# A two-layer encoder on eight cores: layer 1's own-row products in fp32 with whole operands, and two rings of landing slots

## The chip, the cores and the metric

The kernel runs on the 8 cores of one Trainium2 chip, in two dies (cores 0 to 3 and 4 to 7). Every core runs the same program on its own data. The metric is the device time of the slowest core, in microseconds (us). Engines are named as in the profile: PE (TensorE), DVE (VectorE), ACT (ScalarE), POOL (GpSimd), SP (SyncE, which only issues DMAs here).

## The reference

Two streams (512 and 256 tokens of 1024 columns) pass a trunk of two layers with the same weights. For each stream and layer l:

```
h = rms_norm(x, g_mix);    q,k,v = split(h @ w_in[l])           # 1024 x 2304
x += concat(rms_norm(window_attention), rms_norm(dilated_mixture)) @ w_out[l]
h = rms_norm(x, g_cross);  x += softmax((h @ w_cq[l]) k_mem) v_mem @ w_co[l]   # k_mem, v_mem from rms_norm(mem) @ w_ckv[l]
h = rms_norm(x, g_ffn);    g,u = split(h @ w_gu[l])             # 1024 x 5632
x += (gelu(conv3(g)) * u) @ w_down[l]                           # 2816 x 1024
return rms_norm(x, g_final)
```

All of it is fp32. Attention A has 8 query heads and 2 key heads in a window of 128 tokens, B has 8 heads with dilated windows, the cross-attention X has 4 heads over 256 memory rows.

## The kernel before

Five cores share the first stream, three the second. In layer 0 each core computes all 512 rows of its stream; in layer 1 it computes keys and values of all rows, but queries, output projections, cross-attention and feed-forward only for its own block of at most 128 rows (`OWN`). The trunk is one list of work items (class `Plan`), and each engine walks this one list in order and does its part of each item, so the list is the order of every engine. The stages of layer 1 in their order: keys and values (`qkv`), own-row queries (`q1` with chunk 0 and 1), attention, output projection (`lin` with outa, outb) among keys of the memory (`memk`), cross query (`q1` chunk 2), cross-attention, its output projection (coa, cob), feed-forward (`gu1`, `down1`).

**Three terms.** PE works on fp32r operands, which carry fewer bits than fp32. So each fp32 operand is split into a high part (a cast) and a low part (whole minus high), and a product is three matmuls, high by high, high by low, low by high (`acts_first`, L1043). Each 128x1024 tile of weights therefore costs ACT a cast (`w_hi`, L789) and DVE or POOL a subtraction (`w_lo`, L786); `split_engines` (L492) names the engine: in layer 1 POOL for tiles of keys, values and memory, DVE for all others. Activations are turned (transposed) by PE into a bank of PSUM, and split the same way: ACT L1407 or L1409, DVE L1619 or L1621.

**The weights' way.** There are 216 tiles (0 to 215), from 108 on of layer 1. SP fetches them in order into a ring of 4 landing slots, which grows to 8 when the residual rows `X` are no longer needed (L984; a slot is free once its tile's low part is made). Split tiles lie in a ring of 4 slots, which grows to 8 after the attention. `Plan` puts the two items `part` of a tile (high, low) right after the tile whose slot it takes was used up, and past the growth not earlier than `SPLIT_AHEAD` = 7 tiles ahead of its own use. PE takes a tile with both parts made (`weight_slot`, L1036) and tells by `w_freed` that it is used up.

**Own-row products of layer 1.** Six groups: q1 0, q1 1 and q1 2 (8 products each, 4 tiles each), outa and outb (8 products, 4 tiles each), coa and cob (4 products, 2 tiles each): 48 products of 128x128 by 128x512 on 24 tiles. The feed-forward has 66 tiles (150 to 215), of which each holds products of 1024 columns by three.

The turned rows for q1 0 and q1 1 lie in `PL` (hi, lo), the others in `regions`; the summed products are taken out of PSUM by DVE (`add`, L1720 and L1722; `rotate`, L1542 and L1543, whose second half are two additions of POOL, L995 and L996).

## Time and profile before

| | us |
|---|---|
| median of 3 runs (lowest, highest) | 1093.95 (1092.2, 1095.48) |
| profiled execution, its own time | 1094.44 |
| its span on the slowest core, 7 | 1092.7 |
| spans of cores 0 to 7 | 1088.3, 1091.5, 1089.6, 1089.6, 1090.6, 1083.9, 1092.4, 1092.7 |
| busy on core 7: PE, PEld, DVE, ACT, POOL | 1012.3, 867.8, 636.3, 498.5, 324.0 |

The span runs from the first to the last instruction of a core; the time of the execution has some 2 us more around it. PE is the matmuls, PEld the loads of their stationary operand, which overlap them. Numbers such as L1032 are lines of the kernel above; L1032 is the helper that issues every matmul and L1106 the transposes, so groups are told apart by the tensors that they name.

### The profile page before, as it was taken

The numbers are of one execution on the slowest core, as the hardware profiler recorded it, in microseconds if no ns is written. First come the engines' busy times: TensorE is split into PE (matmuls) and PEld (weight loads), VectorE is DVE, ScalarE is ACT, GpSimd is POOL, SyncE is SP. The second block draws the span as 40 slices with busy tenths as digits, with TensorE's granted clock in tenths as the row PEclk, the third lists the DMA queues.
The fourth block names the chain that finished last, engine by engine and source line by source line (L and its number), as shares of the span: only waits on it lengthen the run. The fifth ranks groups of instructions, "written<-read, shape, count | busy, mean of one in ns | idle before, by whom it ended". The sixth has DMA issues, their size and how long they took to land. (4 is left out here: it accounts for less than half of the span.)

```text
span 1092.7 us, 15810 instructions; the slowest of 8 cores (1083.9 to 1092.7 us)
## 1 busy us (share of the span) xinstructions
PE 1012.3 (93%) x5728; PEld 867.8 (79%) x5728; DVE 636.3 (58%) x1205; ACT 498.5 (46%) x937; POOL 324.0 (30%) x170
## 2 busy tenths in 40 slices
PE   5999999898999999999999999999989688789995
PEld 5898999678888788888888888887978587568884
DVE  4457666575546667561256513615545668568995
ACT  4256756566455442322232312225446565456763
POOL 1443123014433235444444444443134011000000
PEclk9999999999999999999999999999989898678887
DMA  7411111212332123332333232322553037458991
GB/s 227 156 59 59 40 40 39 78 39 76 93 103 78 59 77 97 96 99 97 98 93 102 92 104 90 107 89 75 194 157 95 20 101 222 139 169 249 306 312 45
DMA packets 33915, 122.08 MB, mean 112 GB/s; under 512 B 3760, under 2 KB 3888, under 8 KB 33712
## 3 DMA queue, kind: packets, MB, share of 16 engines
q1 hardware_dynamic: 31968, 114.83, 33.7%
q10 hardware_dynamic: 1872, 6.24, 1.8%
q8 instruction: 48, 0.79, 0.3%
q14 instruction: 27, 0.22, 0.1%
HBM read 120.53 MB, written 0.52 MB: 111 GB/s over the span
## 5 line engine op out<-in xcount | busy, mean ns | idle before, releaser
L786 POOL TENSOR_TENSOR w_lo<-w_landed_tile,w_hi 128x1024 fp32r<-128x1024 f32 x113 | 272.8, 2416 | 453.1 <-ACT w_hi L789 426.4
L1032 PE MATMUL ps<-w_hi,x_turned 128*128 128x256 f32 (+1 forms) x1152 | 266.7, 315 | 14.9 <-DVE x_turned L1621 9.3
L1032 PE MATMUL ps<-x_turned,w_hi 128*128 128x512 f32 (+1 forms) x784 | 240.8, 389 | 0.3 <-DVE x_turned L1621 0.3
L789 ACT CAST w_hi<-w_landed_tile 128x1024 fp32r<-128x1024 f32 x140 | 146.2, 1050 | 186.5 <-PE ps L1032 186.3
L1032 PEld LDWEIGHTS ps<-w_hi,x_turned 128*128 128x128 f32 x1152 | 196.7, 197 | 25.4 <-issue 18.1
L1032 PE MATMUL ps<-w_hi,regions 128*128 128x512 f32 (+1 forms) x588 | 187.8, 396 | 2.0 <-DVE regions L1619 2.0
L1032 PE MATMUL ps<-w_lo,x_turned 128*128 128x256 f32 (+1 forms) x576 | 176.8, 307 | 0.0
L1032 PEld LDWEIGHTS ps<-x_turned,w_hi 128*128 128x128 f32 x784 | 146.0, 188 | 29.9 <-DVE x_turned L1621 0.8
L1032 PE MATMUL ps<-x_turned,w_lo 128*128 128x512 f32 (+1 forms) x392 | 152.0, 388 | 0.0
L1032 PEld LDWEIGHTS ps<-w_hi,regions 128*128 128x128 f32 x588 | 114.9, 199 | 24.3 <-issue 2.8
L1032 PEld LDWEIGHTS ps<-w_lo,x_turned 128*128 128x128 f32 x576 | 113.5, 197 | 2.9 <-issue 0.2
L1032 PE MATMUL ps<-w_lo,regions 128*128 128x512 f32 (+1 forms) x294 | 115.7, 394 | 0.0
L1032 PE MATMUL ps<-regions 128*128 128x512 f32 (+4 forms) x546 | 110.9, 399 | 4.3 <-DVE regions L1621 2.5
L1032 PEld LDWEIGHTS ps<-regions 128*128 128x128 f32 (+1 forms) x546 | 79.1, 205 | 21.5 <-issue 4.0
L1032 PEld LDWEIGHTS ps<-x_turned,w_lo 128*128 128x128 f32 x392 | 73.8, 188 | 15.2
L1722 DVE TENSOR_TENSOR x_residual<-ps,x_residual 128x512 f32<-128x512 f32 x40 | 27.6, 689 | 87.2 <-PE ps L1032 86.9
L1407 ACT CAST probs_turned<-ps 128x512 fp32r<-128x512 f32 (+2 forms) x100 | 46.0, 495 | 56.7 <-PE ps L1106 56.5
L1032 PEld LDWEIGHTS ps<-w_lo,regions 128*128 128x128 f32 x294 | 58.5, 199 | 10.3
L1446 ACT ACTIVATE probs<-probs,minus_maxima 128x512 f32<-128x512 f32 (+2 forms) x100 | 62.6, 633 | 8.6 <-DVE minus_maxima L1675 8.4
L1621 DVE SCALAR_TENSOR_TENSOR x_turned<-ps,eye_gains_sinks_valid,x_turned 128x512 fp32r<-128x512 f32 (+1 forms) x56 | 34.1, 633 | 54.7 <-ACT x_turned L1409 54.6
L1106 PE MATMUL ps<-eye_gains_sinks_valid,probs 128*128 128x128 f32 x320 | 50.0, 287 | 5.2 <-DVE regions L1621 2.8
L1750 DVE SCALAR_TENSOR_TENSOR attention_out<-attention_out,masks_conv_pick 128x511 f32<-128x511 f32 x22 | 54.1, 2459 | 0.8
(146 smaller groups left out, 1317.8 us busy)
## 6 DMA issues: line engine op xcount, KB each, us to landing
w_landed_tile<-weights_dram SPq DMA_DIRECT2D x164, 512.0 KB, 3.7
x_residual<-weights_dram SPq DMA_DIRECT2D x52, 512.0 KB, 5.2
masks_conv_pick<-later_dram ACTq DMA_DIRECT2D x1, 1560.0 KB, 6.7
x_residual<-x_in_dram ACTq DMA_DIRECT2D x4, 256.0 KB, 7.6
x_residual<-x_in_dram SPq DMA_DIRECT2D x4, 256.0 KB, 6.6
scratch<-mem_in_dram ACTq DMA_DIRECT2D x2, 512.0 KB, 6.5
attention_out<-mem_in_dram ACTq DMA_DIRECT2D x2, 512.0 KB, 6.0
masks_conv_pick<-masks_own_dram ACTq DMA_DIRECT2D x1, 512.0 KB, 3.6
```

The costliest lines, as they stand in the source:

```text
L786: ins = eng.tensor_tensor(lo, src, hi.bitcast(F32), ALU.subtract)
L789: ins = eng.copy(hi, src) if plan.engines[i][0] == "act" else eng.tensor_copy(hi, src)
L1032: ins = pe.matmul(dst, lhsT, rhs, start=start, stop=stop, skip_group_check=True)
L1106: ins = pe.transpose(PS[:, t_bank(it), i * P:(i + 1) * P], s, EYE[:, :])
L1407: ins = nc.scalar.copy(hi, src)
L1446: nc.scalar.activation(p, p, ACT.Exp, bias=NB[:, col:col + 1], scale=-1.0, accum_out=DEN[:, col:col + 1]).then_inc(exp_done, 1)
L1621: ins = nc.vector.scalar_tensor_tensor(lo, src, gain, hi.bitcast(F32), ALU.mult, ALU.subtract)
L1722: nc.vector.tensor_tensor(x, bank, x, ALU.add).then_inc(added, 1)
L1750: settle([nc.vector.scalar_tensor_tensor(dst[:, 1:end], src[:, 0:end - 1], tap(n, 0), dst[:, 1:end], ALU.mult, ALU.add) for dst, src, n, e ...
```

## The change

The 48 own-row products of layer 1 outside the feed-forward become single fp32 matmuls of whole operands. Their 24 tiles (`direct`) are not split: PE reads them from where they landed. Their turned activations are written once, by one DVE instruction with the gains (or, for ox, one ACT copy), into `xt_whole`. Landing slots are now two rings: 4 whole slots in `X` for direct tiles, which PE frees, and for split tiles 4 slots in `W_IN` and, after the last rotation of keys, 3 more in the masks' and the scratch tensor. SP still fetches all tiles in one order. In `Plan` the ring of split tiles counts split tiles only, and a `part` that follows a direct tile stands no earlier than 3 tiles (`LANDING_TAKES`) after the direct tile whose slot was reused last.

```diff
@@ constants
+IN_MORE, W_MORE, WHOLE_SLOTS = 3, 4, 4
+LANDING_TAKES = 3
+DIRECT = ("w_in", "w_out", "w_cq", "w_co")
...
+def direct(tile):
+    return tile[0] == 1 and tile[1] in DIRECT and not (tile[1] == "w_in" and tile[3] == 4)
@@ class Plan
+    def before_landing(self, i):
+        if i in self.whole_index:
+            n = self.whole_index[i] - WHOLE_SLOTS
+            return self.whole_tiles[n] if n >= 0 else None
+        s = before_in_ring(self.split_index[i], IN_SLOTS, IN_MORE, self.grow_in)
+        return None if s is None else self.split_tiles[s]
...
+        after, soonest, used_up = {}, 0, 0
         for i in range(len(self.tiles)):
-            last = before_in_ring(i, W_SLOTS, self.grow_w)
+            if direct(self.tiles[i]):
+                if self.whole_index[i] >= WHOLE_SLOTS:
+                    used_up = self.whole_tiles[self.whole_index[i] - WHOLE_SLOTS]
+                continue
+            s = self.split_index[i]
+            last = self.before_split(i)
             if last is None:
-                last = "attention done" if i >= W_SLOTS else "start"
-            elif i >= self.grow_w + W_SLOTS:
-                last = max(last, i - SPLIT_AHEAD)
+                last = sum(ends_tile(it) for it in attended) if s >= W_SLOTS else "start"
+            elif s >= self.grow_w + W_MORE:
+                last = max(last, self.split_tiles[s - SPLIT_AHEAD])
+            if s >= W_SLOTS:
+                soonest = last = max(last, soonest, used_up + LANDING_TAKES if used_up else 0)
@@ SP
+                before = plan.before_landing(i)
+                if before is not None and direct(plan.tiles[before]):
+                    sp.wait_ge(w_freed, before + 1)
+                elif before is not None:
                     sp.wait_ge(*made(before, 1))
@@ PE: weight_slot, q1 (lin alike)
+                if direct(plan.tiles[i]):
+                    pe.wait_ge(*landed_tile(i)[1:])
+                    return landed_tile(i)[0]
...
-                    ins = acts_first(PS[:, dense_bank(("rawq", l, c)), :], [a[:, k, :] for a in (xt_own if c == 2 else xt_mix)],
-                                     slot, slice((k % 2) * 512, (k % 2) * 512 + 512), k == 0, k == KD - 1)
+                    ins = mm(PS[:, dense_bank(("rawq", l, c)), :], xt_whole[:, k, :],
+                             slot[:, (k % 2) * 512:(k % 2) * 512 + 512], k == 0, k == KD - 1)
@@ ACT, turn
+                    if turned_whole(l, what) and what != "ox":
+                        act.wait_ge(hi_done, number[it] - 1)
+                        act.sem_inc(hi_done, 1)
+                        return
...
+                    if what == "ox" and l:
+                        at = OX_FIRST + it[3]
+                        nc.scalar.copy(xt_whole[:, at:at + 2, :], PS[:, t_bank(it), 0:2 * P]
+                                       .rearrange("p (k n) -> p k n", k=2)).then_inc(hi_done, 1)
+                        return
@@ DVE, turn
+                    if turned_whole(l, what) and what != "ox":
...
+                        nc.vector.tensor_tensor(xt_whole[:, k:k + 4, :], PS[:, t_bank(it), :].rearrange("p (k n) -> p k n", k=4),
+                                                GC[:, col:col + 4].unsqueeze(2).broadcast_to([P, 4, P]),
+                                                ALU.mult).then_inc(lo_done, 1)
```

How the rows move on two engines. In these listings a row is an instruction with its line, its tensors and its shape, and "x2" stands for so many in a row. The first place is DVE between the scaling of the memory rows (L1602, now L1666) and the rotation of the first query chunk (L1542, now L1606, into probs); L1642 (L1714) takes values out of a bank that PE waits for. Before:

```order
L786 TENSOR_TENSOR w_lo<-x_residual,w_hi 128x1024
L1602 TENSOR_SCALAR attention_out<-attention_out,rstd 128x1024 x2
L786 TENSOR_TENSOR w_lo<-x_residual,w_hi 128x1024 x2
L786 TENSOR_TENSOR w_lo<-w_landed_tile,w_hi 128x1024 x2
L1642 SCALAR_TENSOR_TENSOR regions<-ps,rstd,regions 128x4x64 x2
L1542 TENSOR_TENSOR probs<-ps,rope_tables_times_rstd 128x512
L1543 TENSOR_TENSOR probs<-ps,rope_tables_times_rstd 128x512
```

and now:

```order
L1666 TENSOR_SCALAR attention_out<-attention_out,rstd 128x1024 x2
L1714 SCALAR_TENSOR_TENSOR regions<-ps,rstd,regions 128x4x64 x2
L1606 TENSOR_TENSOR probs<-ps,rope_tables_times_rstd 128x512
L1607 TENSOR_TENSOR probs<-ps,rope_tables_times_rstd 128x512
L1691 TENSOR_TENSOR regions<-ps,regions 128x512
```

The five subtractions of weights are gone from this place. The second place is DVE from the last normalisation of the cross-attention (L1703, now L1775) to the turn of the rows for the feed-forward (L1621, now L1693); L1722 (L1794) adds the products of cob. Before:

```order
L1703 TENSOR_TENSOR attention_out<-attention_out,reciprocals 128x256
L1619 TENSOR_TENSOR regions<-ps,regions 128x256
L786 TENSOR_TENSOR w_lo<-w_landed_tile,w_hi 128x1024
L1722 TENSOR_TENSOR x_residual_own<-ps,x_residual_own 128x512
L786 TENSOR_TENSOR w_lo<-w_landed_tile,w_hi 128x1024
L1722 TENSOR_TENSOR x_residual_own<-ps,x_residual_own 128x512
L1621 SCALAR_TENSOR_TENSOR regions<-ps,eye_gains_sinks_valid,regions 128x128 x4
```

and now:

```order
L1775 TENSOR_TENSOR attention_out<-attention_out,reciprocals 128x256
L827 TENSOR_TENSOR regions<-w_landed_tile,regions 128x1024 x3
L827 TENSOR_TENSOR regions<-masks_conv_pick,regions 128x1024
L827 TENSOR_TENSOR w_lo<-scratch,w_hi 128x1024 x2
L827 TENSOR_TENSOR w_lo<-w_landed_tile,w_hi 128x1024
L1794 TENSOR_TENSOR x_residual_own<-ps,x_residual_own 128x512 x2
L1693 SCALAR_TENSOR_TENSOR regions<-ps,eye_gains_sinks_valid,regions 128x128 x4
```

The subtractions of tiles 150 to 156, the first seven of the feed-forward, now stand together between the normalisation and the two additions.

## Rows read from the trace of the kernel before

**Rows 1.** The cores: span, mean granted TensorE clock.
```profile
core 5: 1083.9 us, clock 0.982
...
core 7: 1092.7 us, clock 0.949
```

**Rows 2.** Windows, core 7 (stretch: us, busy of PE, PEld, DVE, ACT, POOL, clock, DMA).
```profile
800.00:810.00 10.00, 7.48 (x43) 7.51 (x44) 3.57 (x6) 0.00 (x0) 1.42 (x2) 0.66 0.63 203
905.00:915.00 10.00, 8.30 (x46) 7.84 (x47) 7.39 (x24) 4.96 (x10) 0.00 (x0) 0.82 0.75 227
936.00:965.00 29.00, 19.31 (x69) 14.93 (x70) 15.04 (x34) 11.08 (x28) 0.00 (x0) 0.63 0.40 120
1000.00:1060.00 60.00, 59.76 (x239) 49.10 (x238) 55.30 (x77) 41.31 (x48) 0.00 (x0) 0.81 0.99 307
```

**Rows 3.** Windows, core 0, the same columns.
```profile
1000.00:1060.00 60.00, 53.73 (x250) 42.16 (x250) 55.52 (x78) 40.48 (x48) 0.00 (x0) 1.00 0.93 307
```

**Rows 4.** Tile masks_conv_pick, 700 to 830 us: count, ns min/median/max, first and last start.
```profile
L1032 PE MATMUL ps<-x_residual,masks_conv_pick x16: 590/592/592, 758.5 to 764.9; 128*128 128x512 f32 x16
```

**Rows 5.** Timeline, PE, core 7 (start us, us, instructions): two triples of 128x512.
```profile
793.82 0.61 PE L1032 MATMUL ps<-w_hi,probs_turned_low 128*128 128x512 f32 x2
794.50 0.61 PE L1032 MATMUL ps<-w_hi,probs_turned_low 128*128 128x512 f32 x2
```

**Rows 6.** Timeline, PE, core 7: what waited, with idle time and releaser in brackets.
```profile
785.72 0.63 PE L1106 MATMUL ps<-eye_gains_sinks_valid,scratch 128*128 128x128 f32 x4 [1.45 <-POOL scratch L996]
...
802.52 0.55 PE L1032 MATMUL ps<-w_hi,x_turned 128*128 128x256 f32 x1 [3.25 <-DVE regions L1642]
...
822.55 0.36 PE L1032 MATMUL ps<-w_hi,x_turned 128*128 128x256 f32 x1 [0.76 <-POOL w_lo L786]
...
885.12 0.66 PE L1106 MATMUL ps<-eye_gains_sinks_valid,probs 128*128 128x128 f32 x4 [1.52 <-DVE regions L1621]
...
898.85 0.63 PE L1106 MATMUL ps<-eye_gains_sinks_valid,heads_out 128*128 128x128 f32 x4 [1.74 <-ACT heads_out L1439]
...
906.70 1.04 PE L1106 MATMUL ps<-eye_gains_sinks_valid,attention_out 128*128 128x128 f32 x4 [4.45 <-DVE attention_out L1703]
...
917.45 0.72 PE L1106 MATMUL ps<-eye_gains_sinks_valid,x_residual_own 128*128 128x128 f32 x4 [0.61 <-DVE x_residual_own L1720]
...
938.72 0.68 PE L1032 MATMUL ps<-x_turned 128*128 128x256 f32 x3 [1.09 <-DVE minus_maxima L1675]
```

**Rows 7.** Page, part 5: an addition of a sum in PSUM to the residual rows.
```profile
L1722 DVE TENSOR_TENSOR x_residual<-ps,x_residual 128x512 f32<-128x512 f32 x40 | 27.6, 689 | 87.2 <-PE ps L1032 86.9
```

**Rows 8.** Groups by line and form, core 7 (xcount, busy us, mean ns).
```profile
L789 ACT CAST w_hi<-x_residual 128x1024 fp32r<-128x1024 f32 x16 | 16.7, 1054 | 8.3 <-PE ps L1032 8.3
...
L786 POOL TENSOR_TENSOR w_lo<-x_residual,w_hi 128x1024 fp32r<-128x1024 f32 x6 | 14.7, 2462 | 10.8 <-ACT w_hi L789 10.8
...
L786 DVE TENSOR_TENSOR w_lo<-x_residual,w_hi 128x1024 fp32r<-128x1024 f32 x16 | 19.2, 1222 | 3.9 <-ACT w_hi L789 3.2 <-PE ps L1032 0.5 <-DVEq L1785 0.2
```

**Rows 9.** Timeline, POOL, core 7: first half of a rotation.
```profile
822.38 0.76 POOL L995 TENSOR_TENSOR probs<-probs 128x256 f32<-128x256 f32 x1
```

**Rows 10.** Timeline, PE, core 7, from the last turn of cross-attention to the feed-forward.
```profile
954.70 0.66 PE L1106 MATMUL ps<-eye_gains_sinks_valid,attention_out 128*128 128x128 f32 x2 [1.88 <-DVE attention_out L1703]
...
956.37 0.76 PE L1032 MATMUL ps<-w_hi,regions 128*128 128x512 f32 x1 [1.01 <-DVE regions L1619]
...
961.53 0.69 PE L1106 MATMUL ps<-eye_gains_sinks_valid,x_residual_own 128*128 128x128 f32 x4
...
964.71 1.57 PE L1032 MATMUL ps<-regions 128*128 128x512 f32 x3 [2.48 <-DVE regions L1621]
```

**Rows 11.** Timeline, PE, core 7: the last turn of the feed-forward.
```profile
1072.13 0.66 PE L1106 MATMUL ps<-eye_gains_sinks_valid,attention_out 128*128 128x128 f32 x2 [4.24 <-ACT attention_out L1488]
```

**Rows 12.** Timeline, PE, core 0: first product and last turn of its feed-forward.
```profile
960.60 0.68 PE L1032 MATMUL ps<-regions 128*128 128x512 f32 x1 [2.48 <-DVE regions L1621]
...
1067.85 0.66 PE L1106 MATMUL ps<-eye_gains_sinks_valid,attention_out 128*128 128x128 f32 x2 [5.63 <-ACT attention_out L1488]
```

More of the change, by code:

```diff
@@ L475, in down_bank, with ring, before_in_ring, turned_whole @@
     return 0 if (what, c) == (f"down{len(GROUPS) - 1}", 1) else DOWN_BANK
-def ring(i, slots, grow):
+def ring(i, slots, more, grow):
     if i < grow:
         return i % slots
-    return slots + i - grow if i < grow + slots else ring(i - 2 * slots, slots, grow)
-def before_in_ring(i, slots, grow):
-    if grow <= i < grow + slots or i < slots:
-        return None
-    return i - slots if i < grow else i - 2 * slots
+    return slots + i - grow if i < grow + more else ring(i - slots - more, slots, more, grow)
+def before_in_ring(i, slots, more, grow):
+    if grow <= i < grow + more or i < slots:
+        return None
+    return i - slots if i < grow else i - slots - more
+def turned_whole(l, what):
+    return l == 1 and what in ("mix", "out", "cross", "ox")
+def direct(tile):
+    return tile[0] == 1 and tile[1] in DIRECT and not (tile[1] == "w_in" and tile[3] == 4)
 def split_engines(tile, j):
@@ L540, in __init__ @@
                 told += 1
-            if it == ("values", 1, "B1", 0):
-                self.items += after["attention done"]
             if ends_tile(it):
@@ L807, in turn_views @@
                 if l and what != "mix_all":
-                    hi, lo = xt_mix if what == "mix" else xt_own
+                    hi, lo = xt_own
                     return [(hi[:, k + i, :], lo[:, k + i, :], bank[:, i * P:(i + 1) * P],
@@ L974, in _ @@
                     rows_in(3, 1)
-                before = before_in_ring(i, IN_SLOTS, plan.grow_in)
-                if before is not None:
+                before = plan.before_landing(i)
+                if before is not None and direct(plan.tiles[before]):
+                    sp.wait_ge(w_freed, before + 1)
+                elif before is not None:
                     sp.wait_ge(*made(before, 1))
+                elif i not in plan.whole_index and i >= IN_SLOTS:
+                    sp.wait_ge(v_low, plan.valued["prep", 1, "B1", 2, 1])
+                    sp.wait_ge(prepped, plan.roped["prep", 1, "B1", 1, 1])
+                    sp.wait_ge(turned, number["turn", 1, "qk", "B1", 1, 1])
                 elif i >= IN_SLOTS:
@@ L1153, in do @@
                         turned_done(l, "ox" if what in ("coa", "cob") else "out", row if l else row + k)
-                    ins = acts_first(PS[:, dense_bank(("add", l, what, c, t)), :], [a[:, first + k, :] for a in xt(l, t)],
-                                     slot, slice((k % 2) * 512, (k % 2) * 512 + 512), k == 0, k == blocks - 1)
+                    if l:
+                        ins = mm(PS[:, dense_bank(("add", l, what, c, t)), :], xt_whole[:, first + k, :],
+                                 slot[:, (k % 2) * 512:(k % 2) * 512 + 512], k == 0, k == blocks - 1)
+                    else:
+                        ins = acts_first(PS[:, dense_bank(("add", l, what, c, t)), :], [a[:, first + k, :] for a in xt(l, t)],
+                                         slot, slice((k % 2) * 512, (k % 2) * 512 + 512), k == 0, k == blocks - 1)
                     if k == blocks - 1:
```

45 lines of the change are left out of this document (30 added, 15 removed).

## The prediction

> **What bounds the kernel now.** I read the cores first. Core 7 sets the span with 1092.7 us, core 5 ends 8.8 us sooner at a higher mean clock [rows 1]. The times below are of core 7. Layer 0 and the keys and values keep PE full and are not touched, so I looked for PE's waits in layer 1. The reader should see that they are short, and who ends them: POOL and DVE, mostly DVE [rows 6]. The longest are 3.25 us at 802.52 and 4.45 us at 906.70. At both places DVE stands in subtractions of weights, as the first listing of the change shows for 802.52. After these two waits PE also runs at half clock: the stretch 800 to 810 has a granted clock of 0.66, 905 to 915 has 0.82 [rows 2]. The feed-forward is another thing. There DVE is busy for 55.3 of 60 us and DMA has a share of 0.99 on core 7 [rows 2]; core 0 at full clock has 55.5 us of DVE and 53.7 of PE [rows 3]. From the first feed-forward product to the last turn core 7 takes 1072.13 - 964.71 = 107.4 us at a clock of 0.81 [rows 10, 11] and core 0 takes 1067.85 - 960.60 = 107.25 us at 1.00 [rows 12]. So PE's clock doesn't set that stage; its 66 subtractions on DVE do, with 1.22 us each [rows 8]. They are not touched, and what counts is when the stage begins.
>
> **The products.** The trace has fp32 products of this very shape, the picking of own rows: 16 matmul records for 8 products, started over 6.4 us [rows 4]. That is 6.4 / 15 = 0.427 us for a record and 0.85 for a product. A triple in fp32r takes 794.50 - 793.82 = 0.68 us [rows 5]. Each of the 48 products costs 0.17 to 0.18 us more; I take 0.18.
>
> **Query chunks 0 and 1.** 16 products cost 2.9 us. Two waits go: 1.45 us at 785.72, where POOL's addition came late because DVE's rotation stood behind one subtraction and eight small instructions of the turns; and 3.25 us at 802.52 [rows 6]. The clock of 0.66 over 10 us means 6.8 us at half rate; PE was idle for 2.5 of these 10 us, so about 4.3 us of work ran at half rate and lost 2.15 us, which come back without the wait. The next one late is POOL. The parts of tiles 123 to 126 now stand together behind the first query turn. ACT casts (1.05 us), POOL subtracts (2.46 us each [rows 8]), and PE needs tile 123 after four products: 0.6 for ACT's share of the turn + 1.05 + 2.46 = 4.1 us against 3.4, a wait of 0.7. The second turn waits for POOL's two rotating additions (0.76 us each [rows 9]) behind all four subtractions: 0.6 + 1.05 + 4 x 2.4 + 1.5 = 12.8 us against about 11.6 us of PE's work with that first wait, 1.2 more. Together 1.9 in place of the 0.76 us at 822.55: +1.15. Sum of the stage: 2.9 - 1.45 - 3.25 - 2.15 + 1.15 = **-2.8 us**.
>
> **Attention.** Only the turn of outa's rows is there. ACT's four and DVE's four small instructions with a subtraction between them held PE for 1.52 us at 885.12 [rows 6]; one DVE instruction right behind the transposes doesn't. **-1.5 us.**
>
> **Output projection.** 16 products, +2.9. Gone are 1.74 us (898.85, ACT in casts), 4.45 (906.70, DVE in subtractions) and 0.61 (917.45) [rows 6]. Of the clock's loss between 905 and 915, 1.8 us [rows 2], I give back 1.4, since some of it falls into the wait. New is that the parts of tile 137 stand only one product ahead of its neighbour's use: 1.05 + 2.46 = 3.5 us, with the cast behind the taking out of the keys, against some 3.4 us of four products; +0.6. Sum: 2.9 - 6.8 - 1.4 + 0.6 = **-4.7 us**.
>
> **Cross query and cross-attention.** 8 products at a clock of 0.81 cost 8 x 0.18 / 0.81 = +1.8. The wait of 1.09 us at 938.72 for maxima had a subtraction in it; -0.6. The turn of ox is one ACT copy in place of a copy and a subtraction: of the 1.01 us ahead of cob's first product [rows 10], and of the same ahead of coa's, 0.4 goes; I count it once, since the second is lost in the next step. coa's 4 products at the mean clock of 0.63 [rows 2] cost 4 x 0.18 / 0.63 = +1.1. Sum: **+1.9 us**.
>
> **The start of the feed-forward.** This is the part against the change. Tiles 150 to 152 were split before the cross-attention, where DVE is now idle, and 153 to 155 between the additions. Now all seven stand behind the last turn of ox, and the two additions of cob behind them. From that turn (954.70 [rows 10]): 1.05 until its copy is done, 1.05 for the first cast, 7 x 1.2 for the subtractions (ACT's casts run ahead at 1.05), 0.7 for the addition [rows 7]: 11.2 us. Then the turn and split of the feed-forward's rows, 964.71 - 961.53 = 3.2 us [rows 10]. First product 14.4 us after the turn, where it was 964.71 - 954.70 = 10.0. **+4.4 us.** cob's own products, 2 x 1.7 us or at half clock twice that, hide under it. DVE starts the stage with seven tiles made, where it had six and a bit, so its length stays 107.4 us. SP asks for tile 157 only once tile 150 is split, since there are seven slots for split tiles. DMA had moved 307 GB/s [rows 2], 1.7 us for a tile of 0.52 MB; 59 tiles take 101 us from then on, less than the 107.4 + 6 us until the last is needed. I cost that at nothing; this cover is gone if a tile takes over 1.9 us.
>
> **Sum.** -2.8 - 1.5 - 4.7 + 1.9 + 4.4 = -2.7 us of the profiled execution's 1094.44. The median of the runs shown is 0.5 us below it, so 1093.95 - 2.7 gives 1091.3 us. The bounds: the start of the feed-forward costs nothing at the least (ACT and DVE have nothing else there, but PE is idle for 14.4 us less 7) and 4.4 + 3.4 at the most if its first tiles run at half clock; the products cost 48 x 0.17 = 8.2 at full clock and 48 x 0.36 = 17 if all ran at half; the two returns of the clock give between 0 and 2 x 3.4.
>
> A rule of the Trainium skill speaks against denser work on PE: TensorE: Matmul & The Clock Gate, part 1, says that once three cores of a die run dense matmuls, a current limit takes the whole die to 13/16 of the clock. The trace agrees in the level (0.81 on core 7) and not in the extent, since core 5, on the same die, has a mean of 0.982 [rows 1].
>
> **The rivals.** (1) *More comes back*, because the clock stays up through the cross-attention. For it: core 7 has 0.63 there, and core 0 reached its first feed-forward product 4.1 us sooner [rows 2, 10, 12]; core 5 ended 8.8 us sooner. Against it: that stretch is a chain of small steps, PE is busy 19 of 29 us and stays so. It gives some 5 us more: 1086.3. (2) *Slower:* the burst of seven subtractions costs more than itself. PE is idle for most of 14 us ahead of the feed-forward, so it begins at half clock; the ring of eight split tiles is full, so DVE, which sets the stage, stands until PE frees tiles at 2.7 us each where it takes 1.4 at full clock. Four such tiles lose DVE 5 us; with a POOL chain that is 2 us longer than I reckon it is +4.5: 1098.4. It decides from a loss of 6 us at that start on. For it: PE ran at half clock after both long waits. Against it: the half clock was never longer than 7 us, and part of it falls into the idle time. (3) *The limit on the clock* holds cores at 0.81 sooner than now, as PE has fewer pauses. As a mechanism of this kernel: a stretch that PE fills takes 1/0.81 of its time. In the feed-forward that costs nothing, as cores 0 and 7 show [rows 3, 10, 11, 12]; from the wait at 885.12 [rows 6] to 911 it would add 26 x 0.23 = 6 us: 1097. Against it: core 0 has 1.00 even in the dense stage [rows 3]. (4) *The change doesn't do what it says,* if the fp32 products ran as fast as the triples: -8.6 us more, 1082.7. The picking of rows speaks against it [rows 4].
>
> **Chances.** My case 0.52, (1) 0.22, (2) 0.18, (3) 0.05, (4) 0.03. A measurement of this kernel tells a difference from about 0.3%, 3.3 us. My case lies at -2.7 and spreads from -7 to +2: of its 0.52, 0.17 is faster than that bound and 0.35 within. So faster 0.42, same 0.36 (a little of rival 2 is within), slower 0.22. The range takes the spread and the near parts of (1) and (2): 1085.5 to 1099.
>
> **What would show it.** The groups of three matmuls on own rows are gone and 96 fp32 records of 0.43 us stand in their place. No wait of over 1 us at the second value take-out of the keys' chunk or at outb's turn, and no half clock there. PE waits for POOL ahead of the second query turn. DVE has seven subtractions in a row behind the last turn of ox, and PE's first feed-forward product comes 14 us after that turn. 107 us from there to the last turn. The prediction is wrong if PE waits for a landed tile in the projections, if the feed-forward takes over 109 us, or if the first product of it comes within 11 us of the turn of ox.

## The result

The changed kernel takes 1097.95 us (median of 21 runs), the kernel before, on the same chips, 1094.69 us (21 runs). The ratio is **1.0032 [1.0023, 1.0041]**: 0.3% or some 3.5 us slower, where the forecast was 2.7 us faster. The medians are of all runs; the ratio leaves out those in which the cores of a die ran at a lower clock and took longer.

The cores of the profiled execution, as in [rows 1]:

```profile
core 0: 1090.2 us, clock 0.981
...
core 5: 1096.4 us, clock 0.973
...
core 7: 1091.3 us, clock 0.980
```

Another core is now the slowest, and core 7, on which the prediction was worked out, no longer has its stretch at 0.81. A comparison of the two slowest cores would mix the change with that. So I cut the way of PE into stages by the starts of the same instructions in both traces, on core 7, and did the same on the other cores.

| stage (PE's start to PE's start) | before, core 7 | after, core 7 | difference | predicted | after less before, mean of the eight cores (lowest to highest) |
|---|---|---|---|---|---|
| first picking product to the first product of memory values (query chunks 0 and 1) | 108.39 | 111.17 | **+2.8** | -2.8 | +3.4 (+2.6 to +4.2) |
| to the first score of the cross-attention (attention, output projection, cross query) | 69.68 | 64.43 | -5.3 | -4.4 | -4.7 (-6.8 to -3.2) |
| to the second turn of ox | 18.13 | 16.56 | -1.6 | +0.1 | -2.4 (-5.6 to +1.7) |
| to the first feed-forward product | 10.01 | 14.23 | **+4.2** | +4.4 | +5.0 (+4.2 to +5.6) |
| to the last turn of the feed-forward | 107.42 | 107.46 | 0.0 | 0 | +0.9 (-0.3 to +4.8) |

The last two rows of the table answer to [rows 10, 11]. The five differences add up to +0.2 us on core 7, to +2.3 in the mean of the cores and to +10.7 on core 5, now the slowest. One stage has the wrong sign everywhere. Its timeline on core 7, with all engines (start us, us, engine, line, operation; in brackets idle time and what ended it):

```profile
776.59 0.60 PE L1156 MATMUL ps<-eye_gains_sinks_valid,x_residual_own 128*128 128x128 f32 x4
780.00 1.04 ACT L830 CAST w_hi<-w_landed_tile 128x1024 fp32r<-128x1024 f32 x1 [8.29 <-DMA w_landed_tile<-weights_dram]
780.95 0.58 ACT L1471 CAST regions<-ps 128x512 fp32r<-128x512 f32 x1
781.21 2.35 POOL L827 TENSOR_TENSOR w_lo<-w_landed_tile,w_hi 128x1024 fp32r<-128x1024 f32 x1 [7.78 <-ACT w_hi L830]
781.63 0.69 DVE L1691 TENSOR_TENSOR regions<-ps,regions 128x512 fp32r<-128x512 f32 x1 [6.85 <-ACTq L1452]
782.37 0.90 PE L1156 MATMUL ps<-eye_gains_sinks_valid,x_residual_own 128*128 128x128 f32 x3 [5.18 <-DVE regions L1691]
```

Read from the bottom: PE waited 5.18 us for DVE's low part of the keys' turn; DVE waited for ACT's cast of that turn at 780.95; and ACT, which works its queue in order, stood for 8.29 us in front of it on a cast of a weight tile that hadn't landed. That is tile 118, the first split tile behind the four direct ones. The issues of that stretch say the same (line, queue, KB each, median us from issue to landing):

```profile
x_residual<-weights_dram SPq DMA_DIRECT2D x4, 512.0 KB, 9.3
attention_out<-mem_in_dram ACTq DMA_DIRECT2D x2, 512.0 KB, 5.0
w_landed_tile<-weights_dram SPq DMA_DIRECT2D x1, 512.0 KB, 12.8
```

Tile 118 was asked for at 767.10, behind tiles 114 to 117 from 765.03 on, and landed 12.8 us later. The change has a rule against this (a split tile's parts stand at least three tile ends behind the freeing of the slot that the direct tile ahead of it needs), but it counts only from the fifth direct tile on. For the first four nothing is freed, `used_up` stays 0, and tile 118's parts stand in the middle of the key product. All cores have this wait, between 3.3 us (core 0) and 5.5 us (core 1). In its shadow PE's clock falls:

```profile
780.00:790.00 10.00, 7.63 (x52) 7.63 (x53) 3.18 (x5) 2.97 (x6) 3.78 (x3) 0.83 0.00 1
```

(columns as in [rows 2]; the granted clock is 0.83 over the 10 us, so 3.4 us ran at half rate and lost 1.7.) The shortest wait isn't the cheapest one. Core 0 waits only 3.28 us, but its stage takes 111.9, and its clock over the same stretch is 0.66, so 6.8 us ran at half rate and lost up to 3.4:

```profile
780.00:790.00 10.00, 9.12 (x55) 9.13 (x56) 3.18 (x5) 1.75 (x6) 3.48 (x3) 0.66 0.00 1
```

The waits at 785.72 and 802.52 of [rows 6] are gone, as predicted; in the place of 822.55 stand two, of which the first is POOL's:

```profile
817.19 0.35 PE L1079 MATMUL ps<-w_hi,x_turned 128*128 128x256 f32 x1 [0.78 <-POOL w_lo L827]
823.94 0.36 PE L1079 MATMUL ps<-w_hi,x_turned 128*128 128x256 f32 x1 [0.76 <-DVE scratch L1607]
```

They are 1.54 us in sum, where I had put 1.9. But neither is ahead of the second query turn, where the larger of my two was to be: that turn starts at 825.65 without a wait.

In the output projection eight fp32 records take 3.60 us from the first start to the last end. One lasts 0.59 us, as in [rows 4], and overlaps the next, so they start every (3.60 - 0.59) / 7 = 0.43 us. Behind them is the wait on tile 137, which I had put at 0.6 us:

```profile
904.15 3.60 PE L1079 MATMUL ps<-x_residual,attention_out 128*128 128x512 f32 x8
909.94 0.47 PE L1079 MATMUL ps<-x_turned,w_hi 128*128 128x256 f32 x2 [2.19 <-issue]
```

"issue" names no releaser, but POOL's row explains the wait. POOL goes through the mean squares of ob, which DVE finished at 907.4, ahead of the tile:

```profile
907.49 2.34 POOL L827 TENSOR_TENSOR w_lo<-scratch,w_hi 128x1024 fp32r<-128x1024 f32 x1 [29.78 <-DVEq L1641]
```

The start of the feed-forward is what the prediction said: seven subtractions in a row on DVE (951.39 to 959.4; the first three and the additions of cob behind the last are shown), and PE waits for the additions:

```profile
951.39 3.50 DVE L827 TENSOR_TENSOR regions<-w_landed_tile,regions 128x1024 fp32r<-128x1024 f32 x3 [2.02 <-ACT regions L830]
...
959.35 1.48 DVE L1794 TENSOR_TENSOR x_residual_own<-ps,x_residual_own 128x512 f32<-128x512 f32 x2
```

```profile
949.52 0.41 PE L1156 MATMUL ps<-eye_gains_sinks_valid,attention_out 128*128 128x128 f32 x2 [1.74 <-DVE attention_out L1775]
950.57 3.67 PE L1079 MATMUL ps<-x_residual,attention_out 128*128 128x512 f32 x8 [0.64 <-DVEq L1684]
960.18 1.09 PE L1156 MATMUL ps<-eye_gains_sinks_valid,x_residual_own 128*128 128x128 f32 x4 [5.93 <-DVE x_residual_own L1794]
963.75 4.37 PE L1079 MATMUL ps<-regions 128*128 128x512 f32 x12 [2.49 <-DVE regions L1693]
```

Core 5, the slowest, loses 3 us more inside the feed-forward, 1076.27 - 965.79 = 110.5 us. It loses them at two places, half at each. The first 10 us of the feed-forward on core 5 and, from its own start, on core 7:

```profile
965.80:975.80 10.00, 10.00 (x33) 8.01 (x34) 3.48 (x6) 3.93 (x10) 0.00 (x0) 0.70 0.52 181
```

```profile
963.75:973.75 10.00, 9.99 (x40) 8.13 (x41) 4.86 (x9) 5.39 (x11) 0.00 (x0) 0.85 0.60 209
```

At a clock of 0.70 PE works through 33 matmuls where it does 40 at 0.85. DVE has only 3.48 us of work: by the plan the slots for split tiles are full, so it stands until PE frees some. This is rival 2's place. It puts core 5 behind core 7 by 1.5 us, and they stay so far apart up to the turn at 1056.12. Cores 0 and 1 start nearly as slowly (clock 0.73 over the first 10 us) and take 108.1 us. The other 1.5 us of core 5 come near the end, where ACT, and behind it DVE, stand for a tile that hasn't landed:

```profile
1061.45 1.05 ACT L830 CAST regions<-w_landed_tile 128x1024 fp32r<-128x1024 f32 x1 [2.64 <-DMA w_landed_tile<-weights_dram]
```

```profile
1062.60 1.23 DVE L827 TENSOR_TENSOR regions<-w_landed_tile,regions 128x1024 fp32r<-128x1024 f32 x1 [1.91 <-ACT regions L830]
```

In the kernel before, ACT has no wait over 0.3 us for a landing in this stage on any core. In the changed kernel it has at least one of 0.4 us or more on each of the eight.

### The profile page after: what moved, and what is told of

Same layout as the page of the kernel before. It is cut to its first block and busy times, and to the rows that moved or that the text cites. A ratio compares the mean times of both kernels' runs of the same rounds, so it can differ in the third digit from the quotient of the medians.

```text
span 1096.4 us, 15552 instructions; the slowest of 8 cores (1087.2 to 1096.4 us)
## 1 busy us (share of the span) xinstructions
PE 1006.7 (92%) x5680; PEld 843.5 (77%) x5680; DVE 597.7 (55%) x1161; ACT 469.4 (43%) x889; POOL 323.4 (29%) x170
## 5 line engine op out<-in xcount | busy, mean ns | idle before, releaser
L827 POOL TENSOR_TENSOR w_lo<-w_landed_tile,w_hi 128x1024 fp32r<-128x1024 f32 x119 | 287.4, 2419 | 472.4 <-ACT w_hi L830 445.7
L1079 PE MATMUL ps<-x_turned,w_hi 128*128 128x512 f32 (+1 forms) x832 | 250.4, 383 | 3.4 <-issue 3.1
L1079 PEld LDWEIGHTS ps<-x_turned,w_hi 128*128 128x128 f32 x832 | 153.1, 188 | 35.5 <-issue 5.7
L1079 PE MATMUL ps<-w_hi,regions 128*128 128x512 f32 (+1 forms) x544 | 166.2, 382 | 1.7 <-DVE w_lo L827 1.4
L1079 PE MATMUL ps<-x_turned,w_lo 128*128 128x512 f32 (+1 forms) x416 | 158.6, 381 | 0.0
L1079 PEld LDWEIGHTS ps<-w_hi,regions 128*128 128x128 f32 x544 | 101.4, 190 | 21.7 <-ACT w_hi L830 1.8
L1079 PE MATMUL ps<-regions 128*128 128x512 f32 (+4 forms) x516 | 99.3, 387 | 7.1 <-DVE regions L1693 2.5
L1079 PE MATMUL ps<-w_lo,regions 128*128 128x512 f32 (+1 forms) x272 | 103.2, 380 | 0.0
L1079 PEld LDWEIGHTS ps<-regions 128*128 128x128 f32 (+1 forms) x516 | 68.3, 196 | 24.5 <-issue 8.8
L1794 DVE TENSOR_TENSOR x_residual<-ps,x_residual 128x512 f32<-128x512 f32 x40 | 27.5, 689 | 87.2 <-PE ps L1079 86.9
L1693 DVE SCALAR_TENSOR_TENSOR x_turned<-ps,eye_gains_sinks_valid,x_turned 128x512 fp32r<-128x512 f32 (+1 forms) x56 | 34.1, 633 | 54.1 <-ACT x_turned L1473 54.1
L1079 PEld LDWEIGHTS ps<-w_lo,regions 128*128 128x128 f32 x272 | 51.8, 190 | 9.1
```

The lines of the kernel that those rows point to most:

```text
L827: ins = eng.tensor_tensor(lo, src, hi.bitcast(F32), ALU.subtract)
L1079: ins = pe.matmul(dst, lhsT, rhs, start=start, stop=stop, skip_group_check=True)
L1693: ins = nc.vector.scalar_tensor_tensor(lo, src, gain, hi.bitcast(F32), ALU.mult, ALU.subtract)
L1794: nc.vector.tensor_tensor(x, bank, x, ALU.add).then_inc(added, 1)
```

## The experiments

All ratios are to the kernel before, from fresh runs of it on the same chip. The changed kernel stands at 1.0032.

**1. Split tile 118 later.** In the planner's loop:

```diff
             if direct(self.tiles[i]):
+                used_up = i - self.whole_index[i] - 5
                 if self.whole_index[i] >= WHOLE_SLOTS:
                     used_up = self.whole_tiles[self.whole_index[i] - WHOLE_SLOTS]
```

> One edit to the changed kernel: the cast and the subtraction of tile 118 stand behind the first key product that follows the end of tile 112, not of tile 111, some 15 us later. Theory (landing): the changed kernel loses its time at PE's wait of 5.18 us at 782.37, where ACT stood on the landing of tile 118 ahead of the cast of the keys' turn. Then this wait goes, nothing else takes its place (the cast finds the tile landed at 780, and POOL's 2.4 us are over before PE needs the tile at about 803), and half clock behind it goes too: 5 to 5.5 us less than the changed kernel, 1092.5, which is 0.998 of the kernel before. Rival (products): the stage lost its time through the 16 slower products and the turns, and the wait only takes up idle time that would come at a later wait for POOL: less than 1.5 us less, 1096.5 to 1098, a ratio of 1.002 to 1.003.

Measured: 1089.98 us, **0.9967 [0.9954, 0.9979]**, 6.5 thousandths or 7 us below the changed kernel, a little more than the 5 to 5.5 expected. The stage of the query chunks takes 104.7 to 105.3 us on all eight cores, where it took 111.1 to 112.8. PE's turns of the key chunk, core 1:

```profile
776.36 0.60 PE L1157 MATMUL ps<-eye_gains_sinks_valid,scratch 128*128 128x128 f32 x4
776.99 0.59 ACT L1472 CAST regions<-ps 128x512 fp32r<-128x512 f32 x1 [4.38 <-PE ps L1157]
777.50 0.60 PE L1157 MATMUL ps<-eye_gains_sinks_valid,x_residual_own 128*128 128x128 f32 x4
777.68 0.69 DVE L1692 TENSOR_TENSOR regions<-ps,regions 128x512 fp32r<-128x512 f32 x1 [1.99 <-ACTq L1453]
```

ACT casts the turn 0.6 us after it starts, and PE waits at most 0.4 us for it (0.32 on core 7). The rival, that the products cost the time, falls.

**2. Load tile 118 first.** The parts stay; SP asks in another order:

```diff
-            for i in range(N_TILES):
+            for i in sorted(range(N_TILES), key=lambda i: 113.5 if i == 118 else i):
```

> One edit to the changed kernel: SP asks for tile 118 ahead of tiles 114 to 117, not behind them; the parts stay where they are. Theory (landing): tile 118 landed last of seven transfers that were asked for in 765 to 769 (four direct tiles, itself, two of the second input) and took 12.8 us; asked for first it lands some 10 us sooner, before ACT comes to it at 772, so the wait of 5.18 us at 782.37 goes here as well: 5 us less than the changed kernel, ratio about 0.998, the same as with the parts moved. Rival (place in ACT's queue alone): ACT's cast of 1.05 us and POOL's subtraction ahead of the keys' turn cost the time whatever has landed: then the wait stays at over 3 us and the ratio at 1.002 or more.

Measured: 1089.95 us, **0.9973 [0.996, 0.9985]**. The same gain by another way, with ACT's cast and POOL's subtraction where they were:

```profile
773.54 1.05 ACT L830 CAST w_hi<-w_landed_tile 128x1024 fp32r<-128x1024 f32 x1 [1.90 <-PE ps L1079]
776.01 0.59 ACT L1471 CAST regions<-ps 128x512 fp32r<-128x512 f32 x1 [1.43 <-PE ps L1156]
```

(ACT, core 7.) The place in the queue costs nothing once the tile has landed. It was the landing.

**3. The loads of the second input later.**

```diff
-    items += [("pick", l, 0), ("pick", l, 1)] + flat(memory[:2])
+    items += [("pick", l, 0), ("pick", l, 1)]
-    items += flat(chunk[1][:8]) + squares(l, "mix") + flat(chunk[1][8:10]) + [("rstd", l, "mix")] + flat(chunk[1][10:])
+    items += flat(chunk[1][:8]) + squares(l, "mix") + flat(chunk[1][8:10]) + [("rstd", l, "mix")] + flat(chunk[1][10:]) + flat(memory[:2])
```

> One edit to the changed kernel: the two loads of the second input for layer 1, 0.5 MB each, stand behind the key chunk's mean squares in place of ahead of the chunk, some 14 us later. Parts and order of the weights are as in the changed kernel. Theory (transfers): seven transfers of 0.5 MB were under way together and took 1.7 to 1.9 us each; without these two tile 118 lands 3.5 us sooner, at about 776.3 in place of 780.0, and PE's wait at 782.37 falls from 5.2 to 1.5 us or less: 3.5 to 4.5 us less than the changed kernel, ratio about 0.999. Rival (the four direct tiles alone hold tile 118 up, since one queue works them off one after the other and the other queue's loads don't slow it): the wait stays at over 4 us, ratio 1.002 or more.

Measured: 1094.63 us, **0.9998 [0.9985, 1.0011]**, 3.4 thousandths less than the changed kernel, the gain expected. The picture is less even than expected. ACT's wait on tile 118 on cores 0 and 2, and PE's at the turn on core 6:

```profile
774.96 1.05 ACT L830 CAST w_hi<-w_landed_tile 128x1024 fp32r<-128x1024 f32 x1 [3.35 <-DMA w_landed_tile<-weights_dram]
```

```profile
780.48 1.04 ACT L830 CAST w_hi<-w_landed_tile 128x1024 fp32r<-128x1024 f32 x1 [5.73 <-DMA w_landed_tile<-weights_dram]
```

```profile
780.65 1.12 PE L1156 MATMUL ps<-eye_gains_sinks_valid,x_residual_own 128*128 128x128 f32 x4 [2.76 <-DVE regions L1691]
```

At the turn, PE waits 0.3 to 0.4 us on cores 0, 1 and 3, 0.55 on core 7, and between 1.8 and 3.2 us on cores 2, 4, 5 and 6. So the expected 1.5 us or less came on four cores of eight, and the rival's 4 us on none. From SP's issue of tile 118 to ACT's cast it is 7.6 to 10.8 us, where the changed kernel has 11.0 to 12.9, and the kernel of experiment 4, with the same loads, 8.8 to 12.4. In the mean that is 2.3 us less: the other queue's loads do slow the tile. But with five transfers its landing still varies by 3 us between cores: four direct tiles ahead of one are too many either way.

**4. Spread the seven subtractions.** A table takes tiles 150 to 156 out of the planner's rule:

```diff
+PLACED = {150: ("turn", 1, "ox", 0), 151: ("turn", 1, "ox", 0), 152: ("turn", 1, "ox", 0),
+          153: ("turn", 1, "ox", 2), 154: ("turn", 1, "ox", 2), 155: ("add", 1, "cob", 0, 4),
+          156: ("add", 1, "cob", 1, 4)}
...
-            after.setdefault(last, []).extend(("part", 0, i, s) for s in range(2))
+            if i not in PLACED:
+                after.setdefault(last, []).extend(("part", 0, i, s) for s in range(2))
...
             self.items.append(it)
+            self.items += [("part", 0, i, s) for i in sorted(PLACED) if PLACED[i] == it for s in range(2)]
```

> One edit to the changed kernel: the parts of tiles 150 to 152 stand behind the first turn of ox, 153 and 154 behind the second, 155 and 156 behind the two additions of cob; in the changed kernel all seven stand behind the second turn. Theory (burst): DVE's seven subtractions in a row put off the last addition and with it the turn of the feed-forward's rows: PE's wait of 5.93 us at 960.18 falls to about 1 us, the first feed-forward product comes 9.5 to 10.5 us after the second turn of ox where it came 14.2 after, and the kernel is 4 us shorter: 1094, a ratio to the kernel before of 0.9995. Cores 0, 1 and 5 also run the first feed-forward products at full clock, since PE has less idle time ahead of them. Rival (DVE sets the stage): the feed-forward is bound by 66 subtractions on DVE, so a subtraction that is put off past the start is paid for inside it: first product sooner, but the feed-forward from 107.4 to 109 or 110 us, and the kernel at most 2 us shorter, ratio 1.0015 or more.

Measured: 1092.94 us, **0.9987 [0.9975, 1.0]**, 4.5 thousandths less. PE on core 1:

```profile
950.15 0.41 PE L1163 MATMUL ps<-eye_gains_sinks_valid,attention_out 128*128 128x128 f32 x2 [1.74 <-DVE attention_out L1782]
...
955.12 0.63 PE L1163 MATMUL ps<-eye_gains_sinks_valid,x_residual_own 128*128 128x128 f32 x4 [0.25 <-DVE x_residual_own L1801]
959.02 3.01 PE L1086 MATMUL ps<-regions 128*128 128x512 f32 x12 [3.28 <-DVE regions L1700]
```

The wait of 5.93 is 0.25 here and gone on the seven other cores, and the first product comes 8.9 us after the turn of ox (9.5 to 10.5 on the other cores, 14.2 in the changed kernel). On seven cores it runs at full clock: twelve matmuls in 3.01 us, where core 7 of the changed kernel took 4.37. On most cores the stage ahead takes 14.9 us in place of 13.6: PE's wait for DVE's last normalising is 3.05 us there, with three subtractions ahead of it, and 1.74 in the changed kernel.

The feed-forward doesn't lengthen, so the rival falls. It gets shorter in this execution: 105.6 to 106.5 us on the seven cores that start it at full clock, 107.1 on core 7, which takes 4.41 us for the first twelve. The kernel before has the same two lengths: 105.65 us on core 5, whose first twelve take 2.99 us, and 107.2 to 107.4 on the others, with 4.6 to 4.7. So the stage's length goes with the clock at its start, and part of this edit's gain seems to be that.

The edit doesn't touch tile 118, and PE's wait for it is 1.1 to 6.0 us over the cores of this execution.

**5. The burst alone, in the kernel before.** The same edit in the kernel before with `PLACED = {i: ("turn", 1, "ox", 2) for i in range(150, 157)}`.

> One edit to the kernel before: the parts of tiles 150 to 156 all stand behind the second turn of ox, as in the changed kernel; all else is as before. Theory (burst): this alone costs 4.2 to 4.4 us: 1099, a ratio of 1.004, with a wait of PE of about 5 us ahead of the turn of the feed-forward's rows. Rival (something else in the change puts the feed-forward off, such as the clock or the later landing of its tiles): 1 us or less, ratio up to 1.001.

Measured: 1095.21 us, **1.0017 [1.0008, 1.0026]**, some 1.9 us, between both expectations. The wait is there, core 0:

```profile
949.74 0.41 PE L1111 MATMUL ps<-eye_gains_sinks_valid,attention_out 128*128 128x128 f32 x2 [1.74 <-DVE attention_out L1708]
...
960.39 1.09 PE L1111 MATMUL ps<-eye_gains_sinks_valid,x_residual_own 128*128 128x128 f32 x4 [4.90 <-DVE x_residual_own L1727]
963.96 1.62 PE L1037 MATMUL ps<-regions 128*128 128x512 f32 x3 [2.48 <-DVE regions L1626]
```

From the turn to the first product it is 14.2 us, 5.3 more than the 8.9 that core 0 had. But the subtractions that leave the place before the cross-attention give something back there: from the memory values to the first score 67.6 us on core 0 where it was 68.7, and from the score to the turn 15.9 in place of 16.9. Over the eight cores, the start of the feed-forward costs 4.95 us in the mean, the two stages ahead give back 1.5 and 1.8, and the other two stages add 0.3: 1.9 in all, as measured. A burst's price is what it costs where it stands less what its absence saves where it stood. In the changed kernel that return is part of the -5.3 and -1.6 of the stages ahead.

**6. Both edits.** Experiments 1 and 4 in one kernel.

> Both edits at once: tile 118's parts behind the end of tile 112, and the parts of tiles 150 to 156 spread over the two turns of ox and the additions of cob. Theory: the two losses lie in different stages and share nothing, so the gains add up: the changed kernel stands at 1.0032 of the kernel before, the first edit gave 0.0065 and the second 0.0045: a ratio of 0.992, some 1085.5 us. Rival (one gain is paid back in the other place, by the clock or by the feed-forward on DVE): 0.995 or more.

Measured: 1085.72 us, **0.9924 [0.9905, 0.9943]**. The gains add up: 0.0032 - 0.0065 - 0.0045 gives 0.9922.

**7. And tile 137 earlier.** `PLACED` has `137: ("memk", 1, 0, 4)` as well.

> As the last, and the parts of tile 137 stand between the first products of the keys (memk 0), ahead of the mean squares of ob, where they stood behind outb's first product. Theory: in the changed kernel PE waited 2.19 us at 909.94 because POOL, which goes through the same order, stood at the mean squares of ob until 907.4 before it subtracted tile 137. Ahead of them it starts some 1.8 us sooner: the wait falls to 0.4 us or less, and the kernel is 1.8 us shorter than the run before in this list, a ratio of 0.990 to 0.991. Rival (the cast ahead of the turn delays ACT, and DVE's turn of ox follows): no gain, 0.992.

Measured: 1084.11 us, 0.9907 [0.9892, 0.9922]; again on another chip, with the next kernel beside it:

> The kernel with both edits and 137 earlier once more, on the same chip as the run with the distance of 1: 0.9907 again, with an interval that overlaps the first. If the smaller distance is worth its 1 to 2 us, it lies at the same ratio as that run; if it isn't, this one is 1 to 1.5 thousandths faster.

1083.73 us, 0.9918 [0.9895, 0.9942]. Against experiment 6 the gain lies within the intervals. The wait went from 2.2 us on all eight cores to nothing on cores 0, 5 and 7, 0.3 and 0.4 on 2 and 4, and 1.2 to 2.4 on 6, 1 and 3. On core 1:

```profile
902.58 1.04 ACT L838 CAST w_hi<-scratch 128x1024 fp32r<-128x1024 f32 x1 [5.40 <-DMA scratch<-weights_dram]
906.21 0.47 PE L1087 MATMUL ps<-x_turned,w_hi 128*128 128x256 f32 x2 [1.88 <-issue]
```

POOL no longer stands at the mean squares; ACT now waits for the landing, on every core, and how late that is decides. The expected 0.4 us or less holds for five cores of eight; in the repeat two cores have no wait and six have 0.5 to 1.3.

**8. A distance of one tile end in place of three.**

```diff
-LANDING_TAKES = 3
+LANDING_TAKES = 1
...
+                used_up = i - self.whole_index[i] - 3
```

> The changed kernel with tile 118's parts later, as in the first experiment, and with LANDING_TAKES = 1 in place of 3: the parts of a split tile may stand one tile's end behind the freeing of the whole tile that is asked for ahead of it, not three. It moves the parts of 123 to 126 three products forward, those of 137, 140 and 145 by two to five products, and those of 150 to 156 ahead of the cross-attention. Theory (landing): an engine that works in order must not come to a tile before it has landed, so ACT stands on landings ahead of other work at several places: 1 to 3 us in the second query chunk, 1 to 3 in the output projection, and 6 to 9 us ahead of the cross-attention, less the 4 us that the start of the feed-forward gains: 5 to 9 us more than that experiment, ratio 1.001 to 1.005. Rival (the tiles have landed well before, the distance of three only wastes time): as that experiment or faster, 0.993 to 0.997.

Measured: 1099.68 us, **1.0051 [1.0034, 1.0069]**, 8.4 thousandths above experiment 1. The size is at the upper end of what was expected, the places only in part. Query chunks: 103.5 to 105.0 us, not longer. Up to the first score: 60.9 to 65.9, not longer. All of it is ahead of the cross-attention, where PE waited 16.09 us; the first feed-forward product then comes 7.6 to 9.3 us after the turn of ox, not 14.2. ACT and DVE on core 1 (two of the seven tiles, and the maxima behind them):

```profile
928.62 1.04 ACT L831 CAST regions<-w_landed_tile 128x1024 fp32r<-128x1024 f32 x1 [5.01 <-DMA w_landed_tile<-weights_dram]
930.40 1.04 ACT L831 CAST regions<-w_landed_tile 128x1024 fp32r<-128x1024 f32 x1 [0.73 <-DMA w_landed_tile<-weights_dram]
```

```profile
939.90 1.22 DVE L828 TENSOR_TENSOR w_lo<-w_landed_tile,w_hi 128x1024 fp32r<-128x1024 f32 x1 [0.52 <-ACT w_hi L831]
941.04 0.42 DVE L1748 CUSTOM_DVE_ANT_0 probs<-ps,zero 128x256 f32<-128x256 f32 x1
```

```profile
941.52 1.01 PE L1080 MATMUL ps<-x_turned 128*128 128x256 f32 x3 [16.09 <-DVE minus_maxima L1748]
```

The same mechanism as tile 118's, seven tiles long: both engines walk at the pace of the landings, 1.3 to 2.1 us a tile and 1.7 in the mean, with the softmax behind them.

**9. That distance, but for tiles 150 to 156,** which stand as in experiment 4. It tells whether three was too much elsewhere.

> LANDING_TAKES = 1 as in the last experiment, tile 118 behind the end of tile 112, and the parts of tiles 150 to 156 spread as in the second (behind the turns of ox and the additions of cob). Theory: the 5.1 thousandths that the smaller distance lost came from one place, DVE in the subtractions of 150 to 156 ahead of the cross-attention, where PE waited 16 us; in the query chunks and the output projection the tiles had landed and the distance of three only put POOL's work off (the waits for POOL of 0.78 and 2.19 us). Then this kernel is 1 to 2.5 us faster than the one with both edits and the distance of three: 1083.5 to 1084.5, ratio 0.990 to 0.9915. Rival (the earlier parts of 123 to 145 also cost landings somewhere and the gain seen there was chance): 0.9925 or more.

Measured: 0.9924 [0.9901, 0.9946], but at 1129.4 us against 1137.9 us of the kernel before on that chip, with granted clocks of 0.90 to 0.94 in both. Inconclusive; once more on another chip:

> The kernel of the run e9 once more: the chip of that run granted a clock of 0.91 to 0.94 and the kernel before took 1137.9 us on it, so that two thousandths can't be told there. Expected as there: 0.990 to 0.9915 if the smaller distance is worth something away from the cross-attention; 0.9925 or more if not.

1083.96 us, 0.9921 [0.9904, 0.9937]. This lies between the two bounds of the expectation. Beside it stands 0.9918 of experiment 7 on the same chip, and by the expectation of that repeat, equal ratios speak for a gain. But the intervals reach 0.002 to either side and the effect sought was 0.001 to 0.002, so it stays open.

**10. Two subtractions between the turns of ox, not three.** Tile 152 moves to `("turn", 1, "ox", 2)`.

> The kernel with 137 earlier, and one more step: tile 152's parts stand behind the second turn of ox, not the first, so that two and not three subtractions stand on DVE ahead of the additions of coa and the division of the last cross-attention. Theory (DVE): PE's wait ahead of the second turn of ox, 3.05 us with three subtractions and 1.74 with none, falls by 1.2 us, and the start of the feed-forward takes 1.2 more for the third subtraction behind it, of which cob's products hide a part: between 0 and 1 us gained, ratio 0.990 to 0.9907. Rival (half clock behind the wait decides and not DVE): 1.5 us or more gained, with the stage from the score to the turn at 13.6 us on all cores: 0.989 or less.

Measured: 0.9924 [0.9901, 0.9946] on the chip of the low clocks. No gain can be told: the interval only just reaches the first expectation (up to 0.9907) and doesn't reach the rival's 0.989. In the trace PE's wait ahead of the second turn of ox falls from 3.05 us (five cores of experiment 7's first run) to between 1.7 and 1.9, as expected, and six cores wait 1.39 us for the addition of cob in its place. The stage from the score to the turn takes 14.7 to 16.7 us, never the rival's 13.6.

## Why the prediction was wrong

- **The products: mechanism and price were right.** The fp32 records start every 0.43 us at full clock, as those of the picking of rows did.
- **Query chunks 0 and 1, "-2.8 us": this step failed.** Measured +2.8 on core 7 and +2.6 to +4.2 on the others. The sum of the terms in it holds: without the wait on tile 118 (experiment 1) core 7's stage is 104.8 us, 3.6 below the kernel before. One of them had the wrong place: I had POOL's queue delay the second query turn by 1.2 us, which it didn't, while PE waited 0.76 us for DVE to empty a bank. What I left out is where a split tile's landing stands to the engine that casts it. I took over the planner's rule as a guarantee, and worked out POOL's queue behind tiles 123 to 126, for which the rule holds. For tile 118 I looked neither at when its parts now stand nor at how many transfers are ahead of it. Both were there to be read: the diff sets `used_up` only from the fifth direct tile on, and the rate of 1.7 us a tile, which I used for the feed-forward, gives 7 x 1.7 = 12 us for the seven transfers. Counted from the first request at 765.0 that is 777, and ACT came to the tile at 771.7. It landed at 779.9, 12.8 us after its own request. My own list named "PE waits for a landed tile in the projections" as what would make it wrong. That is what came, one engine removed: PE waits for DVE, DVE for ACT, ACT for the tile.
- **Attention, output projection and cross query, -1.5, -4.7 and +1.8, in all -4.4:** measured -5.3 on core 7 and -3.2 to -6.8 on the others, -4.7 in the mean. Right in sum. The wait on tile 137 was 2.19 us, not 0.6: POOL stood at the mean squares of ob, an item of its queue that I had not counted.
- **Cross-attention, -0.6 - 0.4 + 1.1 = +0.1:** measured -1.6 on core 7 and -2.4 in the mean, 2.5 us better than forecast. The stage takes 13.6 us on five cores, with a granted clock of 1.00 on core 0, and 16.5 on three, with 0.79. At full clock coa's eight records take 3.67 us (core 0), on core 7 5.75. This is rival 1's gain, come on some of the cores.
- **Start of the feed-forward, +4.4:** measured +4.2 on core 7 and 4.2 to 5.6 on the others. The seven subtractions took 8.0 us, where I had 8.4. Experiments 4 and 5 confirm the cause; experiment 5 shows that part of it is given back ahead.
- **The feed-forward, unchanged at 107.4:** 107.46 on core 7 and 107.97 in the mean, but 110.5 on core 5, past the 109 that the prediction named as a sign of being wrong. Two things were put at nothing here. One is the clock: that core 7 at 0.81 and core 0 at 1.00 took the same time doesn't say that the clock costs nothing, since both began the stage slowly (4.6 and 4.7 us for the first twelve matmuls) and core 5, which didn't (2.99), took 105.65. The other is the landings: ACT waits for some of them on every core, up to 2.64 us on core 5. Whether the smaller ring of landing slots or the later issue of the tiles brings these waits wasn't tried. Whether the change as a whole made the slow start more likely isn't shown either.
- **The time.** -2.7 with the sign of the failed step turned, +5.6, is +2.9 us; measured is 0.32% or 3.5. That they lie so near is luck: on core 7 the five stages add up to +0.2, in the mean of the cores to +2.3, with the cross-attention 2.5 us better than forecast against the start and the length of the feed-forward 1.5 us worse. Rival 2 gave the right side for a cause that is only a part of it.
- **The current limit on the clock (rival 3)** didn't come: in the changed kernel no core is at 0.81 from 1000 to 1060 us. In experiment 3, two cores of each die were (0, 1, 4 and 5) and two were not, with the same program. The Trainium skill (TensorE: Matmul & The Clock Gate, part 1) has the limit take a whole die; these rows don't agree with it. Cores 0 and 2 of one die:

```profile
1000.00:1060.00 60.00, 59.51 (x255) 49.50 (x253) 55.30 (x78) 41.95 (x48) 0.00 (x0) 0.81 0.99 307
```

```profile
1000.00:1060.00 60.00, 52.97 (x235) 40.83 (x234) 54.35 (x73) 41.64 (x48) 0.00 (x0) 1.00 0.91 296
```

The change is a good one once two places of its order are mended: with them the kernel takes 1084 to 1086 us, 0.8 to 0.9% less than before.

## What to carry to other kernels

When a change brings a second ring of buffers, list for every tile at the seam between the rings what is asked for ahead of it, multiply by the time of a transfer, and compare that with the time at which the first engine comes to it. A rule that holds in the steady state often has no value for the first round. An engine that works in order and stands on a landing stops everything behind it in its queue, so PE's wait will name another engine; follow it back until a DMA or a product ends it. When you move a burst of work, count what its old place gets back as well as what its new place pays. And before you compare two traces, cut them into stages and look at several cores: the slowest core of one execution may be slow for a clock that the other hasn't got.

## What the runs showed of the hardware

- The time from the issue of a 0.5 MB tile to its landing varies with the same loads under way. As the fifth in its queue with two loads on another, tile 118 was cast 11.0 to 12.9 us after its issue on the eight cores of the changed kernel, and 8.8 to 12.4 us in experiment 4, where ACT stood waiting for it on every core; with those two loads gone (experiment 3) it was 7.6 to 10.8 us.
- A wait of PE of 3.28 us was followed by 6.8 us at half rate on core 0, one of 5.18 us by 3.4 us on core 7: what a wait costs by the clock isn't in proportion to its length.
- The clock level of 0.81 fell on pairs of cores: 6 and 7 in the kernel before, 0, 1, 4 and 5 in experiment 3, none in the changed kernel. Within the feed-forward it cost little: 107.4 us on core 7 of the kernel before against 107.25 on core 0 at 1.00. The clock at its start went with more: in the kernel before 107.2 to 107.4 us where the first twelve matmuls took 4.6 to 4.7 us, and 105.65 on the one core where they took 2.99.
- One chip ran the kernel before in 1137.9 us, 4% above the others, with granted clocks mostly of 0.90 to 0.94. The ratio of the kernel of experiment 9 to the kernel before was nearly the same on it, 0.9924, as on another chip, 0.9921.
